# A gated convolution's taps and norms placed among the steps of an attention: first taps on ScalarE, one channel group per step, first norms later

## The edit

The bias and tap 2 of the convolution go from VectorE to ScalarE (`conv_first`). The two other taps stay on VectorE, one channel group in each of the steps 13 to 16, and groups 4 to 7 in step 21. The squares of the first two conv pairs go behind the attention's work on ScalarE; their sums go on TensorE from step 14 to step 18, and into banks 6 and 7 instead of 4 and 5. Their norms go from steps 16 and 17 to steps 20 and 22, and `oz_sums` are taken in the order of their blocks.

```diff
--- before.py
+++ after.py
@@ -247,6 +247,7 @@
         s_o_n = sem("s_o_n")
         s_oT = sem("s_oT")
         s_cu = sem("s_cu")
+        s_tap = sem("s_tap")
         s_z_b = sem("s_z_b")
         s_zsq = sem("s_zsq")
         s_zsum = sem("s_zsum")
@@ -359,8 +360,8 @@
 
             return 7 * blk + min(ENDS.index(p) // 2 * 2 + 2, 7)
 
-        Z_BANKS = (4, 5, 6, 7)
-        OZ_ORDER = (4, 5, 0, 1, 2, 3, 6, 7)
+        Z_BANKS = (6, 7, 6, 7)
+        CONV_AT = (13, 14, 15, 16)
 
         def h_merged(w, n):
 
@@ -643,6 +644,13 @@
                 nc.scalar.activation(oT[:, 2 * m:2 * m + 2, :], ps[:, 6 + m % 2, :].rearrange("p (g s) -> p g s", g=2),
                                      ACT.Copy, scale=gsub[:, 0:1]).then_inc(s_oT, 1)
 
+            def conv_first(g):
+
+                act.wait_ge(s_cu, g // 4 + 1)
+                tap = R_CW + GROUPS * 2 + g
+                nc.scalar.activation(z[:, g, :], cu[:, g, :], ACT.Identity, bias=cols[:, R_CB + g:R_CB + g + 1],
+                                     scale=cols[:, tap:tap + 1]).then_inc(s_tap, 1)
+
             def z_square(m):
 
                 act.wait_ge(s_z_b, m + 1)
@@ -667,12 +675,11 @@
                                      accum_out=hsq[:, t, w:w + 1]).then_inc(s_sq, 1)
 
             for m in range(UNITS + 2):
-                if m == 14:
+                if m in (13, 14):
+                    conv_first(2 * m - 26)
+                    conv_first(2 * m - 25)
+                if m == 16:
                     z_square(0)
-                    z_square(1)
-                if m == 15:
-                    z_root(0)
-                    z_root(1)
                 if m % 4 == 3:
                     g_first(m // 4)
                 if m >= 2:
@@ -694,8 +701,15 @@
                 act.dma_start(ple_w[k], a["w_ple_proj"][0, k * P:(k + 1) * P, :]).then_inc(ple_in[k], 16)
             act.wait_ge(s_o_ss, UNITS)
             nc.scalar.activation(o_rs[:], o_ss[:], ACT.Sqrt, bias=eps[:, 0:1], scale=1.0 / DV).then_inc(s_o_root, 1)
+            z_square(1)
+            z_root(0)
+            z_root(1)
             g_first(4)
+            conv_first(4)
+            conv_first(5)
             oT_evac(0)
+            conv_first(6)
+            conv_first(7)
             oT_evac(1)
             oT_evac(2)
             g_first(5)
@@ -1028,17 +1042,13 @@
                     rs = o_rs[:].rearrange("p (g t) -> p t g", t=T)[:, t, :].unsqueeze(2).to_broadcast([P, HEADS, DV])
                     nc.vector.tensor_tensor(o3, o3, rs, ALU.mult).then_inc(s_o_n, 1)
 
-            def conv(m):
-
-                dve.wait_ge(s_cu, m // 2 + 1)
-                for g in (2 * m, 2 * m + 1):
-                    def tap(w):
-                        return cols[:, R_CW + GROUPS * w + g:R_CW + GROUPS * w + g + 1]
-                    link(nc.vector.tensor_scalar(z[:, g, :], cu[:, g, :], tap(2), cols[:, R_CB + g:R_CB + g + 1],
-                                                 ALU.mult, ALU.add))
-                    for w, lag in ((1, 1), (0, 2)):
-                        link(nc.vector.scalar_tensor_tensor(z[:, g, lag:S], cu[:, g, 0:S - lag], tap(w), z[:, g, lag:S],
-                                                            ALU.mult, ALU.add))
+            def conv(g):
+
+                dve.wait_ge(s_tap, g + 1)
+                for w, lag in ((1, 1), (0, 2)):
+                    tap = cols[:, R_CW + GROUPS * w + g:R_CW + GROUPS * w + g + 1]
+                    link(nc.vector.scalar_tensor_tensor(z[:, g, lag:S], cu[:, g, 0:S - lag], tap, z[:, g, lag:S],
+                                                        ALU.mult, ALU.add))
 
             def conv_gate(m):
 
@@ -1067,7 +1077,7 @@
                 dve.wait_ge(*((s_oT, b + 1) if b < 4 else (s_z, b - 3)))
                 a11, a12 = ozT[:, 2 * b, 0:P], ozT[:, 2 * b + 1, 0:P]
                 a21, a22 = ozT[:, 2 * b, P:S], ozT[:, 2 * b + 1, P:S]
-                n = 4 * OZ_ORDER.index(b)
+                n = 4 * b
                 nc.vector.tensor_tensor(oz_s[:, 0, b, :], a21, a22, ALU.add).then_inc(s_oz_s, 1)
                 nc.vector.tensor_tensor(oz_s[:, 2, b, :], a11, a21, ALU.subtract).then_inc(s_oz_s, 1)
                 dve.wait_ge(s_oz_s, n + 1)
@@ -1083,27 +1093,26 @@
                 if u == OT_UNIT + 3:
                     conv_gate(2)
                     conv_gate(3)
-                    oz_sums(3)
+                    oz_sums(1)
                 g_right(u + 3)
                 if u < UNITS:
                     weights(u)
-                if u in (12, 13):
-                    conv(u - 12)
-                    conv_gate(u - 12)
-                if u in (16, 17):
-                    conv_norm(u - 16)
+                if u in CONV_AT:
+                    conv(CONV_AT.index(u))
+                if u == 14:
+                    conv_gate(0)
+                if u == 16:
+                    conv_gate(1)
                 if u == OT_UNIT - 2:
                     o_norm()
-                    oz_sums(4)
                 if u == OT_UNIT:
-                    conv(2)
-                    oz_sums(5)
+                    conv_norm(0)
                 if u == OT_UNIT + 1:
-                    conv(3)
+                    for g in range(4, 8):
+                        conv(g)
+                if u == OT_UNIT + 2:
+                    conv_norm(1)
                     oz_sums(0)
-                if u == OT_UNIT + 2:
-                    oz_sums(1)
-                    oz_sums(2)
 
             def h_merge(w):
 
@@ -1133,13 +1142,17 @@
                 nc.vector.tensor_tensor(rows(0, 1), product(3), uh[2], ALU.add).then_inc(s_blk_c, 1)
                 nc.vector.tensor_tensor(rows(1, 0), uh[3], product(4), ALU.subtract).then_inc(s_blk_c, 1)
 
+            oz_sums(2)
+            oz_sums(3)
             g_right(G_UNITS + 3)
+            oz_sums(4)
+            oz_sums(5)
             conv_norm(2)
+            g_right(G_UNITS + 4)
             oz_sums(6)
-            g_right(G_UNITS + 4)
             conv_norm(3)
+            g_right(G_UNITS + 5)
             oz_sums(7)
-            g_right(G_UNITS + 5)
             for n in range(3, W_UNITS):
                 w, q = W_ORDER[n]
                 if q == 3:
@@ -1485,7 +1498,7 @@
                     attn_turn(u - 1)
                 if u >= OT_UNIT:
                     o_turn(u - OT_UNIT)
-                if u == 14:
+                if u == OT_UNIT - 2:
                     z_sum(0)
                     z_sum(1)
 
@@ -1494,7 +1507,7 @@
                 pe.wait_ge(s_zsq, m + 1)
                 pe.wait_ge(s_const, 3)
                 if m < 2:
-                    pe.wait_ge(s_blk_c, 4 * 3)
+                    pe.wait_ge(s_o, UNITS - 1 + m)
                 else:
                     pe.wait_ge(s_oT, m + 1)
                 nc.tensor.matmul(ps[:, Z_BANKS[m], :], ones[:], zsq[:, m % 2 * 2:m % 2 * 2 + 2, :], start=True, stop=True).then_inc(s_zsum, 1)
@@ -1503,6 +1516,8 @@
                 pe.wait_ge(s_o_n, T)
                 if m >= 2:
                     pe.wait_ge(s_oT, m - 1)
+                else:
+                    pe.wait_ge(s_zroot, m + 1)
                 for g in range(2):
                     for t in range(T):
                         mm = nc.tensor.transpose(ps[:, 6 + m % 2, g * S + t * P:g * S + (t + 1) * P],
@@ -1595,8 +1610,6 @@
                     pe.wait_ge(s_blk_c, (4 * 7 + 1, 4 * 7 + 2, 4 * 8 + 1, 4 * 8 + 2)[j])
                 elif j < 2:
                     pe.wait_ge(s_blk_c, 4 * (blk - 2) + j + 3)
-                    if blk == 4:
-                        pe.wait_ge(s_zroot, j + 1)
                 else:
                     pe.wait_ge(s_blk_c, 4 * (blk - 1) + j - 1)
 
@@ -1652,7 +1665,7 @@
                 if w == 0 and p in (1, 2, 4):
                     pe.wait_ge(*((s_oT, k2 + 1) if k2 < 4 else (s_z, k2 - 3)))
                 elif w == 0:
-                    pe.wait_ge(s_oz_s, 4 * OZ_ORDER.index(k2) + 4)
+                    pe.wait_ge(s_oz_s, 4 * k2 + 4)
                 if p in (5, 7, 6, 4):
                     g_sum_ready(pe, unit_of.index((blk, k2 // 2)), {5: 1, 7: 1, 6: 2, 4: 3}[p])
                 if k2 == 0 and j % 2 == 0:
```

## What the kernel has to compute

```python
def short_gated_conv(gate_b, gate_c, u, conv_w, conv_b, g_conv):
    """y = B * conv_w3(C * u), causal depthwise width-3 conv; then per-group RMS norm."""
    cu = gate_c * u
    conv = lax.conv_general_dilated(cu, kern, window_strides=(1,), padding=[(CONV_WIDTH - 1, 0)], ...)
    z = gate_b * (conv + conv_b)
    z = rms_norm(z.reshape(b, s, CONV_GROUPS, CONV_GROUP_DIM), g_conv.reshape(CONV_GROUPS, CONV_GROUP_DIM))
    return z.reshape(b, s, D_CONV)

def reference(...):
    xn = rms_norm(h, g_mix[i])
    proj = xn @ w_in[i]
    q, k, v, gate_b, gate_c, u = jnp.split(proj, splits, axis=-1)
    attn_out = diff_attention(q, k, v, ...)                    # 8 heads, 2 blocks of 128 queries
    conv_out = short_gated_conv(gate_b, gate_c, u, ...)        # 8 groups of 128 channels
    h = h + jnp.concatenate([attn_out, conv_out], axis=-1) @ w_o[i]
    h = h + hierarchical_moe(rms_norm(h, g_ffn[i]), ...)       # 32 experts
    gate = jax.nn.sigmoid(rms_norm(h, g_ple[i]) @ w_ple_gate[i])
    h = h + gate * (p[i] @ w_ple_proj[i])
```

## The kernel as it stood

| what | value |
|---|---|
| time, median of 3 (lowest, highest) | 1499.17 us (1498.98, 1499.55) |
| the profiled execution: own time, span | 1499.78 us, 1498.1 us |
| TensorE busy | 1461.7 us, 98% of the span |
| VectorE busy | 566.3 us, 38% |
| ScalarE busy | 217.9 us, 15% |
| DMA, mean over the span | 333 GB/s |
| TensorE / VectorE busy from 250 to 270 us | 18.47 / 18.18 us of 20 |
| TensorE / VectorE busy from 270 to 290 us, granted clock | 17.95 / 12.32 us of 20, 0.83 |
| TensorE / VectorE busy from 310 to 330 us | 19.96 / 19.20 us of 20 |
| TensorE / VectorE busy from 330 to 350 us | 20.00 / 18.39 us of 20 |

### Profiler output for the unedited kernel

How to read it: one execution, slowest core, us unless ns; L and a number is a source line. 1 busy time by engine, 2 the same in 40 slices (tenths; PEclk the granted TensorE clock), 3 DMA queues, 4 the chain that set the end, 5 groups by cost and what they waited for, 6 DMA issues and landing times.

```text
span 1498.1 us, 22094 instructions
## 1 busy us (share of the span) xinstructions
PE 1461.7 (98%) x9188; PEld 926.1 (62%) x9188; DVE 566.3 (38%) x971; ACT 217.9 (15%) x439; POOL 46.4 (3%) x59
## 2 busy tenths in 40 slices
PE   7999999999999999999999998999999999999997
PEld 3444899898876574565565563755655655554443
DVE  7668777798643111112112122012012111121774
ACT  2110222300122101101101101011011011010310
POOL 0008300000000000000000000000000000000000
PEclk9999999999999999999999999999999999999999
DMA  9565334355439999999999999999999999999630
GB/s 366 175 211 201 149 142 143 140 197 225 166 118 409 427 427 428 430 428 429 428 429 428 428 428 426 427 427 427 428 428 429 428 428 428 427 426 423 255 140 28
DMA packets 44227, 499.22 MB, mean 333 GB/s; under 512 B 4840, under 2 KB 7048, under 8 KB 8840
## 3 DMA queue, kind: packets, MB, share of 16 engines
q1 hardware_dynamic: 41184, 492.85, 79.4%
q10 hardware_dynamic: 2984, 5.52, 1.4%
HBM read 494.68 MB, written 3.67 MB: 333 GB/s over the span
## 4 chain that ended last, share of the span: by engine, by line
PE 88%; DMA 9%; DVE 2%; issue 1%; ACT 0%; SPq 0%; ACTq 0%; DVEq 0%
PE ps L1789 24%; PE ps L1810 15%; PE ps L1545 10%; PE ps L1615 9%; PE ps L1743 8%; PE ps L1662 6%; PE ps L1882 6%; PE ps L1771 6%; DMA xa<-in_moe 4%; DMA ring<-in_moe 4%; PE ps L1727 1%; PE ps L1455 1%; DMA ring<-in_w_qkv 0%; PE ps L1799 0%; PE ps L1401 0%
## 5 line engine op out<-in xcount | busy, mean ns | idle before, releaser
L1789 PE MATMUL ps<-ring,xa 128*64 128x256 f32 x3584 | 395.2, 381 | 5.7 <-DMA ring<-in_moe 4.8
L1789 PEld LDWEIGHTS ps<-ring,xa 128*64 128x64 f32 x3584 | 258.8, 137 | 136.3 <-DMA ring<-in_moe 7.5
L1810 PE MATMUL ps<-ring,work 128*64 128x512 f32 x896 | 196.2, 594 | 1.5 <-DMA ring<-in_moe 1.0
L1299 DVE TENSOR_TENSOR h<-ps,h 128x512 f32<-128x512 f32 x128 | 88.5, 691 | 248.2 <-PE ps L1771 248.2
L1292 DVE TENSOR_TENSOR work<-ps,work 128x256 f32<-128x256 f32 x32 | 13.6, 424 | 429.1 <-PE ps L1789 429.1
L1810 PEld LDWEIGHTS ps<-ring,work 128*64 128x64 f32 x896 | 63.1, 137 | 122.4 <-issue 118.0
L1743 PE MATMUL ps<-work,xn 128*128 128x128 f32 x1024 | 120.9, 276 | 0.0
L1743 PEld LDWEIGHTS ps<-work,xn 128*128 128x128 f32 x1024 | 116.8, 192 | 6.2 <-issue 6.2
L1771 PE MATMUL ps<-bias,work 128*128 128x512 f32 x256 | 114.8, 599 | 0.0
L1615 PE MATMUL ps<-ring 128*128 128x128 f32 x768 | 95.2, 275 | 0.0
L1615 PEld LDWEIGHTS ps<-ring 128*128 128x128 f32 x768 | 90.4, 192 | 0.0
(11 more groups left out here) (261 smaller groups left out, 1159.8 us busy)
## 6 DMA issues: line engine op xcount, KB each, us to landing
ring<-in_moe SPq DMA_DIRECT2D x168, 2048.0 KB, 25.3
xa<-in_moe SPq DMA_DIRECT2D x24, 2048.0 KB, 28.0
ring<-in_w_qkv SPq DMA_DIRECT2D x24, 1024.0 KB, 7.8
ring<-in_w_bcu SPq DMA_DIRECT2D x24, 1024.0 KB, 4.8
ring<-in_wo SPq DMA_DIRECT2D x16, 1024.0 KB, 4.8
ring<-in_gate SPq DMA_DIRECT2D x16, 1024.0 KB, 18.9
xa<-in_xT SPq DMA_DIRECT2D x4, 512.0 KB, 8.7
h<-in_x SPq DMA_DIRECT2D x2, 1024.0 KB, 11.6
```

The lines of the kernel that those rows point to most:

```text
L1299: nc.vector.tensor_tensor(hb, ps[:, (c + 2) % 4, :], hb, ALU.add).then_inc(s["add"], 1)
L1789: m = nc.tensor.matmul(ps[SLOTS * half:SLOTS * (half + 1), 2 + 2 * e + w, 0:SUB], xg[:, k, SLOTS * e:SLOTS * (e + 1)], rows[:, kk, SUB * h ...
L1810: m = nc.tensor.matmul(ps[SLOTS * e:SLOTS * (e + 1), 4 + c, :], hidT[:, e, k % 2, SLOTS * (k // 2):SLOTS * (k // 2 + 1)], rows[e][:, k, :] ...
```

## Measured

New time over old: 0.9974, so close to no change.

| kernel | median us | lowest to highest | runs |
|---|---|---|---|
| before | 1499.08 | 1497.37 to 1500.76 | 10 |
| changed | 1495.43 | 1494.15 to 1496.09 | 10 |

The ratio is 0.9974, 95% interval 0.9965 to 0.9983: 3.65 us less.

The account below looks back on a forecast made before the run. TensorE, busy 98% of the span, was taken to bound the kernel. 1499.2 - 6.7 (wait and clock) + 2.4 (new idle) = 1494.9 us, with a clock-dip allowance 1495.2 us; range 1492.2 to 1498.6.

Parts of the forecast that it names:

- wait and clock together: TensorE from 272.05 to about 277.5 us: removing the 3.58 us idle and the half clock behind it saves 3.6 + 3.1 us.
- a lighter VectorE: Experiments' rival, steps 12 and 13: VectorE's lighter load was the cause; taps put back would give 1498 to 1499 us; no chance given.
- three things that the change does about the wait: First taps off VectorE, the rest by group, squares behind the attention's evictions: together they take away about 6.7 us.
- What was given back: Start of output projection: norms moved to steps 20 and 22 make block sums late, some 2.4 us of new TensorE idle time.
- The clock dip that was allowed for: Start of output projection: the clock may fall behind the new waits; the allowance takes the forecast from 1494.9 to 1495.2 us.

## Afterwards

### Why the prediction was right

**The main cause: the order of ScalarE's instructions in one step.** ScalarE had the squares of the convolution output ahead of the eviction of an attention output. The second square waited for VectorE's gate, so the eviction, which needed nothing of VectorE, waited too, and TensorE with it: 3.58 us idle, and then a granted clock of 0.50. With the squares moved behind the eviction and the copy of a transposed tile in the same step, and nothing else changed, the kernel went from 1498.92 to 1494.87 us. The whole change gave 1495.43 against 1499.08 us.

**What the clock cost.** TensorE was busy until 268.5 us, then idle for 3.58 us; the granted clock was 0.78 on the mean from 270 to 272 us, while it idled, and 0.50 from 272 to 276 us, the lower of its two levels (1.2 GHz in place of 2.4), and four passes took 3.41 us that take 1.72 at the higher one. The Trainium skill, "TensorE: Matmul & The Clock Gate", Part 1, says that there are two such levels and that idling leads to the lower one; the 0.50 and 1.00 of these traces agree. The prediction put wait and clock together at 3.6 + 3.1 = 6.7 us. Counted from start to start of the same products, with those of the changed kernel beside them, the wait cost 3.75 us and the lower clock 2.96 us, 6.71 together. From a small product near the kernel's start, which the change leaves alone, to the last transposes ahead of the output projection, the way became 6.98 us shorter. This step held; where the other 0.27 us lie stays open.

**The rival: a lighter VectorE.** With tap 2 of four groups on ScalarE alone, the same wait still took 2.54 us and the clock still fell; the kernel took 1497.08 us, about half of the gain. With these taps all back on VectorE and the new places of the squares, sums and norms kept, it took 1494.97 us, and from that early product to the last sums of squares in the output projection its trace has the same 321.31 us as the changed kernel's. The prediction named three things that the change does about the wait (first taps moved, the rest by group, the squares behind the evictions) and didn't say which one counts. The last alone removes the wait ahead of the scores and gives the whole net gain, 4.89 us of that way against the 4.70 of the whole change.

**What the later sums add.** With only the squares moved, TensorE still waited 0.99 and 0.29 us for them, since their sums stood in the same step. The whole change takes these sums four steps later, where they cause no wait, and reaches the last transposes 2.09 us earlier than with the squares moved alone. It loses 2.28 us again behind them. No run moved the sums alone, so that they are worth the 2.09 us is read from the traces and not shown by an experiment.

**A second rival: the table loads.** In the traces ScalarE has a table load of 1283 ns where it goes over from the exponentials to the square root or back. The change also takes the square root out from between the exponentials, and with it two of the four table loads in this part. The Trainium skill, "ScalarE: Activation LUTs", section "Table sets: the hidden batching unit", advises batching functions by their set; the traces show the loads go away. They cost nothing here: the kernel with only the squares moved has all four of them and the full net gain, and no wait of TensorE in its trace ends at one.

**What was given back.** The prediction said that two norms of 3.35 + 0.88 us, moved to steps in which VectorE is full, would make the sums of the first two blocks late and idle TensorE for 2.4 us at the start of the output projection (about 0.7 and 1.7 us). The waits were 0.51 and 1.24 us, and TensorE's progress lost 2.28 us there. The idle time of a row is less than what a wait costs, because back-to-back products overlap in the rows: from start to start the two waits cost 0.78 and 1.50 us. With the norms two steps earlier both waits vanished and the 2.28 us with them, which shows the norms as their cause; a new wait of 0.70 us behind a delayed merge, and 1.29 us of progress with it, took part of the gain, and the kernel took 1493.93 us.

**The clock dip that was allowed for** behind these waits, 0.3 us of the forecast, did not come: the granted clock was 1.00 from 330 to 350 us. This term was too large.

**The sum.** 1499.2 - 6.7 + 2.4 + 0.3 = 1495.2 us was forecast, 1495.43 us measured. The difference is smaller than the spread of the runs (1494.15 to 1496.09), so the agreement to 0.2 us is partly luck. The forecast gain was 4.0 us. In the profiled executions 4.70 us were gained up to the output projection and 5.30 at the end, while the medians differ by 3.65; no run explains that difference.

### What to carry to other kernels

In these traces ScalarE ran its instructions in program order, also where a later one was ready and TensorE waited 3.58 us for it. So before a side job that waits for a slow producer is put into it, look at what stands behind it, and whether TensorE waits for that. Read which instruction ended the wait, and then what stood ahead of it on its own engine; here the fix was two squares moved behind an eviction and a copy in the same step, and the shifting of work between engines added nothing to it. When a job is moved out of the way, add up the load of its new place, step by step against TensorE's pace: one norm of 4.2 us in a full step made 1.75 us of new waits and cost 2.28 us of progress.

### What the runs showed of the hardware

- Two short waits with work between them (0.99 and 0.29 us) left the granted clock at 1.00, as did 0.51 and 1.24 us at the output projection, while single waits of 2.54 and 3.58 us came with 0.50. In the longer one the clock fell while TensorE idled (0.78 from 270 to 272 us); around the shorter it fell only at about 272 us, when TensorE was busy again. No run tells whether the length of a wait or the work between waits decides.
- A first tap on ScalarE (128 x 256, scale and bias from memory) takes 587 ns, against 410 ns on VectorE.
- The first 28 products of the kernel, far ahead of the change, took from 14.14 to 15.11 us in six executions; a gain of a few microseconds is best read from an instruction behind them.
